# A seven-product scheme for the down projection of four of six blocks, in one sequence with the gate and up products

## What was changed

The four blocks in the middle (b = 1 to 4) have their down projection made with the seven-product scheme: the two halves of the eight chunks against pairs of output columns and the two halves of the positions. It is cut into four steps, each of two column pairs (m = 0, 1), with four matmuls of 128 x 512 to a product where a gate/up pair has eight. Steps and pairs form one sequence of units and share the buffers n1, n2, n3, the weight sums and the banks; two banks serve even units and two serve odd ones, and a unit's product one is issued before product four of the unit ahead of it. The additions to hT of a step are made by GpSimd (six) and VectorE (two, straight from PSUM). VectorE also makes sums of fT per block (dS1, dS2, the third in place, dS4). The first and the last block keep the plain down projection. The load of pT moves from the start of the kernel to the end of the steps, as dS1 takes its place.

```diff
+CB = {0: 0, LASTB: 1}
+def _units():
+    us = []
+    for b, nb in enumerate(BLOCKS):
+        us += [("p", s) for s in range(BLK0[b] // 2, (BLK0[b] + nb) // 2)]
+        if b not in CB:
+            us += [("d", 4 * (b - 1) + i) for i in range(4)]
+    return us
+UNITS = _units()
+UI = {nm: u for u, nm in enumerate(UNITS)}
+NU = len(UNITS)
+def _consumed():
+    done, n = [], 0
+    for kind, _ in UNITS:
+        done.append([n + 1, n + 1] if kind == "p" else [n + 1, n + 2])
+        n = done[-1][1]
+    return done
+FC = _consumed()
...
+    dS1 = reg(O_P + 2624, 4096, BF16).rearrange("p (k t) -> p k t", k=4)
+    dS2 = reg(O_P + 6720, 4096, BF16).rearrange("p (k t) -> p k t", k=4)
+    dS4 = [reg(O_S + o, 1024, BF16) for o in (38912, 39936, 41984, 44032)]
+    dS4lo = reg(O_S + 38912, 2048, BF16).rearrange("p (k t) -> p k t", k=2)
+    dS4hi = reg(O_S + 40960, 4096, BF16).rearrange("p (k e t) -> p k e t", k=2, e=2)[:, :, 1, :]
...
-        for s in range(NPAIR):
-            for k in (1, 2, 6, 5, 7, 4, 3):
-                if (s, k) in ((1, 1), (1, 2)):
-                    continue
-                seq += [(k, s, m) for m in range(2)]
-                if (s, k) == (0, 2):
-                    seq += [(i, 1, m) for i in (1, 2) for m in range(2)]
-        return {nm: i + 1 for i, nm in enumerate(seq)}
-    WP = _products()
-    def abank(s, m):
-        return bank[(0, 3)[m] if s % 2 == 0 else (6, 7)[m]]
+        for u in range(NU):
+            if u == 0:
+                ks = [(1, 0), (2, 0), (1, 1), (2, 1), (6, 0), (5, 0), (7, 0), (4, 0), (3, 0)]
+            else:
+                first = UNITS[u][0] == "d" and UNITS[u - 1][0] == "p"
+                ks = [(k, u) for k in ((6, 5, 7) if u == 1 else (5, 6, 2, 7) if first else (2, 6, 5, 7))]
+                if u + 1 < NU:
+                    ks.append((1, u + 1))
+                ks += [(4, u), (3, u)]
+            seq += [(k, v, m) for k, v in ks for m in range(2)]
+        return seq
+    PSEQ = _products()
+    WP = {nm: i + 1 for i, nm in enumerate(PSEQ)}
...
+    def afree(u, m):
+        kind, s = UNITS[u]
+        if kind == "p" and m == 0:
+            return f_s21, s + 1
+        return f_f21, FC[u][m]
...
+        kind, s = UNITS[u]
+        if kind == "d":
+            w = wt(("fd", (s // 4 + 1, 2 * (s % 4) + m)), 16)
+            return w[:, 0:4, :], w[:, 4:8, :], w[:, 8:12, :], w[:, 12:16, :]
...
+    def dcols(u, m):
+        c = 4 * (UNITS[u][1] % 4) + 2 * m
+        return c, c + 1
+    def bpairs(u):
+        v = u - UNITS[u][1] % 4
+        return v - 4, v - 1
+    def dsum(u):
+        return UNITS[u][1] // 4
+    fA11, fA12 = fT[:, 0:4, half[TA]], fT[:, 4:8, half[TA]]
+    fA21, fA22 = fT[:, 0:4, half[TB]], fT[:, 4:8, half[TB]]
...
+        def prod1(u, m):
+            e.wait_ge(*wl(u, m)[0])
+            if u == 0:
                 e.wait_ge(o_dve, 27 + m)
-            elif s == 1:
+            elif u == 1:
                 e.wait_ge(n_std, 1 + m)
-            elif m == 0:
-                e.wait_ge(f_s21, s - 1)
             else:
-                e.wait_ge(f_f21, s - 1)
-            b11, b21, b12, b22 = wpair(s, m)
-            for k in range(8):
-                if s == 0 and m == 0:
+                e.wait_ge(*afree(u - 2, m))
+            xs = a11
+            if UNITS[u][0] == "d":
+                xs = fA11
+                e.wait_ge(f_f11, FC[bpairs(u)[0] + 1][1])
+                e.wait_ge(f_f12, FC[bpairs(u)[0] + 1][1])
+            b11, b21, b12, b22 = wpair(u, m)
...
+        def prod6(u, m, k0=0, k1=None):
             if k0 == 0:
-                e.wait_ge(f_n1, 2 * s + m + 1)
-                e.wait_ge(w_t2, 2 * s + m + 1)
-            if s == 0:
+                e.wait_ge(f_n1, 2 * u + m + 1)
+                e.wait_ge(w_t2, 2 * u + m + 1)
+            xs = sA2
+            if u == 0:
                 e.wait_ge(a_s2, k1 // 4)
-            for k in range(k0, k1):
-                r = e.matmul(abank(s, m)[:, :], lhsT=w8(wt2[m])[:, k, :], rhs=sA2[:, k, :], start=False, stop=(k == 7),
-                             skip_group_check=True)
-            if k1 == 8:
+            elif UNITS[u][0] == "d":
+                xs = dS2
+                e.wait_ge(a_s2, 2 * dsum(u) + 4)
+            r = chain(u, m, wk(u, wt2[m]), xs, k0, k1)
+            if k1 in (None, 8):
                 r.then_inc(w_p, 1)
...
+        def prod7(u, m):
+            e.wait_ge(f_n2, 2 * u + m + 1)
+            e.wait_ge(w_t3, 2 * u + m + 1)
+            xs = sA3
+            if u == 0:
+                e.wait_ge(a_s3, 1)
+            elif UNITS[u][0] == "d":
+                xs = fA21
+                e.wait_ge(a_s3, dsum(u) + 2)
+            b11, b21, t3, b22 = wpair(u, m)
+            chain(u, m, t3, xs).then_inc(w_p, 1)
...
+        def unit(u):
+            step = UNITS[u][0] == "d"
+            if u == 0:
+                for v in range(2):
+                    for k in (prod1, prod2):
+                        k(v, 0)
+                        k(v, 1)
+                for k0 in (0, 4):
+                    prod6(0, 0, k0, k0 + 4)
+                    prod6(0, 1, k0, k0 + 4)
+                ks = (prod5, prod7)
+            elif u == 1:
+                ks = (prod6, prod5, prod7)
+            elif step and UNITS[u - 1][0] == "p":
+                ks = (prod5, prod6, prod2, prod7)
+            else:
+                ks = (prod2, prod6, prod5, prod7)
+            for k in ks:
+                k(u, 0)
+                k(u, 1)
...
+                for i in range(4):
+                    unit(UI["d", 4 * (b - 1) + i])
+                continue
...
+            def hadd(c, tt, t, done):
+                hs = hT[:, c, half[tt]]
+                e.tensor_tensor(out=hs, in0=hs, in1=t, op=ALU.add).then_inc(done, 1)
+            for i in range(4):
+                u = UI["d", 4 * (b - 1) + i]
+                if u == UI["d", 0]:
+                    e.wait_ge(fd_dve, 32)
+                for m in range(2):
+                    e.wait_ge(f_c11, 2 * u + m + 1)
+                    hadd(dcols(u, m)[0], TA, n1[m], f_f11)
+                for m in range(2):
+                    e.wait_ge(f_c22, 2 * u + m + 1)
+                    hadd(dcols(u, m)[1], TB, n3[m], f_f22)
+                for m in range(2):
+                    e.wait_ge(f_c12, 2 * u + m + 1)
+                    hadd(dcols(u, m)[1], TA, n2[m], f_f12)
+                    loads_after(("fd", (b, 2 * i + m)))
...
+        for m in range(2):
+            snap(0, m, 1, n1, f_n1, f_f11)
+        for u, (kind, s) in enumerate(UNITS):
+            if kind == "p":
+                silu(n1[0], u, f_c11, f_s11)
+            for m in range(2):
+                snap(u, m, 6, n2, f_n2, f_f12)
+            for m in range(2):
+                snap(u, m, 7, n3, f_n3, f_f22)
+            if kind == "p":
+                silu(n3[0], u, f_c22, f_s22)
+            if u + 1 < NU:
+                for m in range(2):
+                    snap(u + 1, m, 1, n1, f_n1, f_f11)
+            if kind == "p":
+                e.wait_ge(w_p, WP[4, u, 0])
+                if u:
+                    e.wait_ge(f_f21, FC[u - 1][1])
+                e.activation(out=sl21, in_=abank(u, 0)[:, :], func=AF.Silu).then_inc(f_s21, 1)
+                silu(n2[0], u, f_c12, f_s12)
...
+        def fsum12(b, k0):
+            ks = slice(k0, k0 + 2)
+            n = 2 * b + 1 + k0 // 2
+            pa, pz = UI["p", BLK0[b] // 2], UI["p", BLK0[b] // 2 + 3]
+            for done in (f_f21, f_f22, f_f11, f_f12):
+                e.wait_ge(done, FC[(pz if k0 else pz - 1) if done in (f_f21, f_f22) else pa + 1][1])
+            e.tensor_tensor(out=dS1[:, ks, :], in0=fA21[:, ks, :], in1=fA22[:, ks, :], op=ALU.add).then_inc(a_s1, 1)
+            e.wait_ge(a_s1, n)
+            e.tensor_tensor(out=dS2[:, ks, :], in0=dS1[:, ks, :], in1=fA11[:, ks, :], op=ALU.subtract).then_inc(a_s2, 1)
+        def fsum3(b):
+            e.tensor_tensor(out=fA21, in0=fA11, in1=fA21, op=ALU.subtract).then_inc(a_s3, 1)
+        def fsum4(b):
+            pz = UI["p", BLK0[b] // 2 + 3]
+            e.wait_ge(f_f11, FC[pz][1])
+            e.wait_ge(f_f12, FC[pz][1])
+            e.wait_ge(a_s2, 2 * b + 2)
+            e.wait_ge(w_p, WP[3, pz, 1])
+            e.tensor_tensor(out=dS4lo, in0=fA12[:, 0:2, :], in1=dS2[:, 0:2, :], op=ALU.subtract).then_inc(a_s4, 1)
+            e.tensor_tensor(out=dS4hi, in0=fA12[:, 2:4, :], in1=dS2[:, 2:4, :], op=ALU.subtract).then_inc(a_s4, 1)
...
+            if b not in CB:
+                for i in range(4):
+                    u = UI["d", 4 * (b - 1) + i]
+                    if i == 0:
+                        fsum3(b)
+                    c11(u)
+                    wsum34(u)
+                    if i == 0:
+                        fsum4(b)
+                    c22(u)
+                    for m in range(2):
+                        hs = hT[:, dcols(u, m)[0], half[TB]]
+                        e.wait_ge(w_p, WP[4, u, m])
```

(263 more changed lines are left out.)

82 lines of the change are left out of this document (41 added, 41 removed).

## The computation

```python
n2 = rmsnorm(h, g_ffn[i])
f = silu(n2 @ w_gate[i]) * (n2 @ w_up[i])      # (8192, 2048) @ (2048, 5632), twice
h = h + f @ w_down[i]                          # (8192, 5632) @ (5632, 2048)
# before it: the combined projection, both mixers, their merge and w_o
# after it: h = h + sigmoid(rmsnorm(h) @ w_ple_gate) * (p @ w_ple_proj), final rmsnorm
```

## Where the time went without the edit

| | |
|---|---|
| time, median of 3 | 1809.99 us (1807.3 to 1876.31) |
| profiled execution | 1811.17 us |
| its span, slowest core (cores: 1797.1 to 1809.6) | 1809.6 us |
| TensorE busy | 1747.1 us, 97% |
| VectorE busy | 798.2 us, 44% |
| ScalarE busy | 424.9 us, 23% |
| GpSimd busy | 535.4 us, 30% |
| matmuls | 9258 |
| granted TensorE clock, mean | 0.987 to 0.991 by core |

### Profiler output for the unedited kernel

How to read it: one execution, slowest core, us unless ns; L and a number is a source line. 1 busy time by engine, 2 the same in 40 slices (tenths; PEclk the granted TensorE clock), 3 DMA queues, 4 the chain that set the end, 5 groups by cost and what they waited for, 6 DMA issues and landing times.

```text
span 1809.6 us, 26838 instructions; the slowest of 8 cores (1797.1 to 1809.6 us)
## 1 busy us (share of the span) xinstructions
PE 1747.1 (97%) x9258; PEld 906.4 (50%) x9258; DVE 798.2 (44%) x1155; ACT 424.9 (23%) x783; POOL 535.4 (30%) x551
## 2 busy tenths in 40 slices
PE   7989899999999999997999999999999999999996
PEld 5778555544444444433444444444444444444665
DVE  4523245532222222168654344345334434444786
ACT  4533103211111111122022012102102201236555
POOL 1479612111112213443122112112202211247333
PEclk9989999999999999998999999999999999999998
DMA  9775645734444458832635444534454454555513
GB/s 221 144 121 86 91 79 98 131 82 86 71 70 70 71 83 153 173 66 41 112 71 93 82 71 82 104 61 92 84 90 76 80 90 70 93 93 98 91 71 117
DMA packets 69106, 170.22 MB, mean 94 GB/s; under 512 B 23792, under 2 KB 30064, under 8 KB 68976
## 3 DMA queue, kind: packets, MB, share of 16 engines
q0 software_dynamic: 36864, 134.37, 44.8%
q1 hardware_dynamic: 31296, 33.36, 6.3%
q10 hardware_dynamic: 816, 0.79, 0.1%
HBM read 290.17 MB, written 12.65 MB: 167 GB/s over the span
## 4 chain that ended last, share of the span: by engine, by line
PE 88%; DMA 4%; DVE 4%; issue 1%; SPq 1%; ACT 1%; POOL 0%; DVEq 0%; POOLq 0%; ACTq 0%
PE bank L468 47%; PE bank L682 5%; PE bank L848 5%; PE bank L743 4%; PE bank L753 4%; PE bank L730 4%; PE bank L761 4%; PE bank L771 4%; PE bank L705 4%; PE bank L720 4%; DMA big<-x_ph 2%; PE bank L508 2%; DVE big L1547 1%; DMA big<-u_way 1%; SPq L1757 1%
## 5 line engine op out<-in xcount | busy, mean ns | idle before, releaser
L468 PE MATMUL bank<-big 128*128 128x512 bf16 (+6 forms) x4916 | 913.0, 347 | 15.0 <-DMA big<-u_way 13.2
L468 PEld LDWEIGHTS bank<-big 128*128 128x128 bf16 (+1 forms) x4916 | 472.5, 99 | 444.6 <-issue 16.4
L904 POOL DMA_DIRECT2D big<-wflat x253 | 139.5, 558 | 396.0 <-PE bank L468 288.0
L1658 DVE TENSOR_TENSOR big<-big,bank 128x512 f32<-128x512 f32 x192 | 131.8, 687 | 169.3 <-PE bank L468 169.1
L1253 ACT ACTIVATE big<-bank 128x512 f32<-128x512 f32 x132 | 78.5, 597 | 525.6 <-PE bank L705 315.8
L991 POOL TENSOR_TENSOR big<-big 128x512 bf16<-128x512 f32 x32 | 40.4, 1261 | 269.8 <-DVE big L1530 269.8
L848 PE MATMUL bank<-big 128*128 128x384 bf16 (+1 forms) x768 | 119.0, 308 | 0.0
L682 PE MATMUL bank<-big 128*128 128x512 bf16 x512 | 110.8, 379 | 0.0
L848 PEld LDWEIGHTS bank<-big 128*128 128x128 bf16 x768 | 75.2, 98 | 37.2 <-issue 1.0
L730 PE MATMUL bank<-big 128*128 128x512 bf16 x352 | 82.1, 387 | 9.5 <-DVE big L1601 8.8
L1589 DVE TENSOR_TENSOR big<-big,bank 128x512 f32<-128x512 f32 x44 | 30.2, 687 | 132.6 <-ACT big L1253 132.6
(11 more groups left out here) (149 smaller groups left out, 1604.0 us busy)
## 6 DMA issues: line engine op xcount, KB each, us to landing
big<-wflat POOLq DMA_DIRECT2D x254, 512.0 KB, 7.7
big<-x_ph SPq DMA_DIRECT2D x16, 528.0 KB, 13.6
big<-x_res SPq DMA_DIRECT2D x16, 512.0 KB, 4.6
out<-big SPq DMA_DIRECT2D x8, 768.0 KB, 3.7
u_way<-big SPq DMA_DIRECT2D x8, 264.0 KB, 2.8
big<-u_way SPq DMA_DIRECT2D x64, 33.0 KB, 6.6
v_way<-big SPq DMA_DIRECT2D x8, 256.0 KB, 5.2
big<-v_way SPq DMA_DIRECT2D x64, 32.0 KB, 3.2
```

Source lines behind the costliest of these rows:

```text
L468: r = e.matmul(out, lhsT=l, rhs=rh, start=(i == 0), stop=(i == n - 1))
L904: e.dma_start(out=slots[SLOT_OF[i]], in_=w_d[:, i * SLOT:(i + 1) * SLOT]).then_inc(d_w[min(SLOT_OF[i], NBASE)], 16)
L1658: e.tensor_tensor(out=hs, in0=hs, in1=bank[dbank[g % 4]][:, :], op=ALU.add).then_inc(fd_dve, 1)
```

## On the chip

The kernel now needs 1.5% more time.

The kernel became slower: the undisturbed runs after the change took 1833.87 and 1839.51 us against 1807.3 to 1810 us before, a ratio of 1.0154 with an interval of 1.0134 to 1.0174.

What follows compares the result with a forecast made beforehand. TensorE was taken to bound the kernel where the change acts. 1810 - 27.6 (matmuls) - 5.9 (old stops) + 10 (new waits) = 1786 us; leaning slightly lower, it predicted 1784 us, range 1776 to 1799 us.

Steps and rivals of the forecast that it cites:

- 128 matmuls less: Four blocks' down projections: 224 matmuls each in place of 256, at 0.2157 us a matmul, saving 27.6 us.
- The stops between blocks: TensorE's five waits for VectorE's last addition of the block before, at a pair's first product; 5.9 us would go.
- A step's work on VectorE: Eight additions at 0.688 us and weight sums at half of (1.086 + 0.680 + 1.224 + 0.678) us, about 9.2 us.
- GpSimd's 8.7 us: GpSimd's work in a step: six additions at 1.267 us or more and two loads at 0.55 us.
- the step's 12.1 us: TensorE's time for the 56 matmuls of a step, in which the other engines' work was to fit.
- waits of 10 us in all: TensorE's new waits, 2.5 us on each of four blocks, from the first step plus small ones in other steps.
- The first step of a block: Where the order was called tight: product seven was to come 1.5 to 3 us late.
- the reason that the forecast gave: In a block's first step VectorE also makes the sums of fT, some 4.5 us, ahead of or among c11, third sum, c22.
- The other twelve steps: Steps behind the first of each block; the forecast gave them only half a microsecond of wait here and there.
- The strongest way to the other side: VectorE and GpSimd slow each other, each of 16 steps loses about 2.3 us more, ending at 1820 us; no own chance.

## Afterwards

### Why the prediction was wrong

The main cause: GpSimd's additions to hT hold up VectorE's third weight sum in nearly every step, and product seven waits for it. The third sum took 2172 ns where the other sums of its size took 418 to 499 ns; TensorE stood 38.9 us for it and ran at a granted clock of 0.97 between 1000 and 1600 us. With the same instructions and the third sum alone moved a unit earlier, the kernel took 1786.97 to 1788.6 us in place of 1833.87 and 1839.51; with GpSimd's additions cut to 16 of their 512 columns it took 1784.48 us in one run, and the sum 439 ns; and with GpSimd merely made to wait for the sum, the cores of an undisturbed die took 1776 to 1785 us in place of 1819 to 1832.

Point by point:

- *TensorE bounds the stretch at 0.2157 us a matmul, and 128 matmuls less are 27.6 us.* Right: 9130 matmuls in place of 9258, and once the waits were moved away the kernel ran at 1780 us, 26 us below the kernel before, with some 8 us of small stops left from 840 to 1720 us.
- *The stops between blocks, 5.9 us, go.* Right but for 0.5 us at the end of the first block.
- *A step's work on VectorE is 9.2 us, its weight sums at half the time of the pairs' sums.* Here the prediction failed. Its third sum of a step costs half of 1224 ns, 0.61 us; it measured 2.17 us. The rows had four sums of one shape, one type and one operation at 680, 678, 1086 and 1224 ns. I took the two long ones as the price of those sums and halved it. They were sums of about 680 ns and a wait: in the kernel before single third sums of a pair took from 682 to 2447 ns, and with nothing of GpSimd's to meet a third sum of half the size takes 416 ns. A wait isn't halved with the size. It grows with what the other engine does there, and the change put three additions of 1278 ns where a pair has one product of about 1470 ns.
- *GpSimd's 8.7 us and VectorE's 9.2 us both fit in the step's 12.1 us, so waits of 10 us in all are left.* The totals fit, but a wait is decided by what runs at the same moment, and this term was mis-sized for it. The first step of a block, where the forecast put its waits, had 9.5 us of them in four blocks, near the 10 us, though for two reasons: with GpSimd's additions cut short 5.9 us are left, for the reason that the forecast gave. The other twelve steps, for which it had next to nothing, had 29.4 us in eleven stops. Together these are the 38.9 us, and for the lower clock behind them, some 18 us more, the sum had no term.
- *The strongest way to the other side: the two engines slow each other, 2.3 us in each step.* Named, and its stops sized about right (16 times 2.3 us against 38.9 us), but left out of the sum, and its 1820 us lay outside the stated range. It put the cause in how busy the two engines are, not in one sum among three additions, and it was without the clock that falls behind such stops.
- Not in the forecast at all: product one issued a unit early asks for its weights early. In the third pair they had not landed. With that product put back in the kernel that makes the third sum early, it took 1780 us in place of 1787, 7 us less: 5.5 us of wait, and matmuls at the lower clock behind it.

The account on the slowest cores, from the first product three to the first matmul of the embedding gate: 816.6 us before, 848.5 us after, 31.9 us more. Of it -27.6 us are the matmuls and -5.4 us the old stops; +38.9 us are the third sums and +4.2 us the weights (4.9 us, where another wait of 0.7 us had been). That leaves 21.8 us. A clock of 0.97 over 600 us, and of 0.91 over the 35 us of work around the late weights, gives 0.03 x 600 + 0.09 x 35, an estimate of 21 us. The pace of the matmuls agrees: from 1000 to 1600 us 2511 of them kept TensorE busy for 560.54 us, 0.2232 us each against 0.2157 before, which is 19 us. The clock's part is also seen from the run with the third sum moved: 49 us faster, of which the waits in the trace are 38.9 - 6.4 = 32.5 us, which leaves 17. (The spans differ by 22.5 us only, as the slowest core of the changed kernel had come to this stretch 8.5 us sooner.)

VectorE and GpSimd getting in each other's way is stated in the Trainium skill, page "SBUF — State Buffer", section "Who interferes with whom": an instruction of VectorE with two inputs in SBUF contends with one of GpSimd that reads SBUF, through a shared read interface, and the order of issue decides which of the two is blocked. The traces agree on who meets whom: the third sums, with both inputs in SBUF, grew from 439 to 2172 ns with the size of GpSimd's additions, and c11, with one input in PSUM, stayed at 685 ns beside the same additions. On the order they do not: a third sum that the trace has as begun 0.23 us ahead of GpSimd's addition stood through that one and two more. But for issuing loads, no run here kept GpSimd busy without reading SBUF, so that it is the reading is not shown by this case.

### What to carry to other kernels

When rows of one shape, type and operation have different means, take the lowest as the cost and the rest as a wait, and find out for whom, before you scale any of them. When work is moved to GpSimd, lay its instructions beside VectorE's SBUF-to-SBUF ones in the order of time: what counts is which of them is wanted next, and here moving one instruction past another was worth 49 us of 1837. Work that is issued earlier also asks for its inputs earlier; look up when they land.

### What the runs showed of the hardware that was not expected

- A third sum was held up across a gap. GpSimd's addition ended at 1017.81 us, a load was issued, and the next addition began at 1018.34 us; VectorE's waiting sum of 0.4 us did not get done in between, but 0.3 us behind the last addition, 4.8 us after its start. Nor had it helped that the sum began 0.23 us ahead of the first of them (1016.30 and 1016.53 us). In the one step where the next addition came 1.30 us behind the last instead of 0.53, the sum was done in the gap, 0.3 us behind the addition and 1.8 us after its start. With GpSimd made to wait for the sum, so that no further addition could follow, the sum was done 0.3 us behind the addition too, while the load was issued. What decides this is open.
- Of the eleven stops of 2.6 to 3.0 us eight were followed by matmuls at a lower clock: the eight behind the stop took 2.3 to 3.5 us in place of 1.89. Three were followed by none (at 1038, 1198 and 1341 us). Stops of the same 2.62 us stand on both sides, so the length of a stop alone does not tell. With the third sum moved, eleven stops of up to 0.9 us left the clock at 1.00 from 1000 to 1600 us.
